# Differential attention: the squares of the projected q and k on VectorE, one turn behind their copy

**Trace summary.** The page is one execution under the profiler, slowest core; times in us unless marked ns, Lnnn a source line. Parts: engine busy times, 40 slices in busy tenths (PEclk is TensorE's granted clock), DMA queues, the critical chain, the costliest instruction groups (busy, mean ns, idle before and its releaser), DMA issues.

```text
span 1914.7 us, 36084 instructions; the slowest of 8 cores (1906.2 to 1914.7 us)
## 1 busy us (share of the span) xinstructions
PE 1812.6 (95%) x11492; PEld 891.0 (47%) x11492; DVE 1174.2 (61%) x2537; ACT 761.1 (40%) x1173; POOL 127.1 (7%) x175
## 2 busy tenths in 40 slices
PE   3599999999999999989999999999999999999998
PEld 1234444444434444455556555554444444444443
DVE  0567788878653782256666666664443666666666
ACT  5411111111185443678888888871146111111110
POOL 2000000000043110000000000000025000000000
PEclk7799999999999999999999999999999999999999
DMA  9955433371253040031100011106203112211104
GB/s 241 169 98 88 72 56 56 56 121 34 67 169 76 1 78 1 1 62 19 19 18 2 19 19 24 24 2 175 46 33 67 34 34 37 59 38 34 34 1 176
DMA packets 19809, 112.83 MB, mean 59 GB/s; under 512 B 2952, under 2 KB 4016, under 8 KB 11568
## 3 DMA queue, kind: packets, MB, share of 16 engines
q0 software_dynamic: 11184, 82.84, 23.6%
q1 hardware_dynamic: 8448, 27.69, 4.1%
HBM read 168.18 MB, written 16.78 MB: 97 GB/s over the span
## 4 chain that ended last, share of the span: by engine, by line
PE 83%; ACT 6%; issue 4%; DMA 3%; DVE 3%; POOL 0%; another core or an unknown queue 0%; ACTq 0%; DVEq 0%; POOLq 0%
PE psum L833 16%; PE psum L827 16%; PE psum L847 15%; PE psum L1004 5%; PE psum L1062 5%; PE psum L1038 4%; DMA arena<-wblob 3%; PE psum L1125 3%; PE psum L936 3%; PE psum L901 3%; PE psum L930 3%; ACT arena L1275 3%; PE psum L986 3%; PE psum L882 3%; PE psum L1108 2%
## 5 line engine op out<-in xcount | busy, mean ns | idle before, releaser
L1417 DVE SCALAR_TENSOR_TENSOR arena<-psum,arena 128x512 f32<-128x512 f32 x704 | 478.0, 742 | 0.4 <-PE psum L847 0.3
L1218 ACT ACTIVATE arena<-psum 128x512 f32<-128x512 f32 x176 | 104.9, 596 | 745.1 <-PE psum L827 745.1
L827 PE MATMUL psum<-arena 128*128 128x512 bf16 x1408 | 338.7, 383 | 16.8 <-ACT arena L1198 6.6
L847 PE MATMUL psum<-arena 128*128 128x512 bf16 x1408 | 335.9, 379 | 2.5 <-ACT arena L1171 0.9
L833 PE MATMUL psum<-arena 128*128 128x512 bf16 x1408 | 333.8, 380 | 0.0
L1275 ACT ACTIVATE arena<-psum 128x1024 bf16<-128x1024 f32 (+1 forms) x288 | 273.3, 975 | 76.6 <-PE psum L1038 74.3
L1406 DVE TENSOR_TENSOR arena<-arena,psum 128x512 bf16<-128x512 f32 x176 | 121.0, 688 | 289.7 <-PE psum L833 245.9
L827 PEld LDWEIGHTS psum<-arena 128*128 128x128 bf16 x1408 | 138.7, 99 | 189.9 <-issue 29.6
L847 PEld LDWEIGHTS psum<-arena 128*128 128x128 bf16 x1408 | 135.4, 98 | 175.5 <-issue 17.7
L833 PEld LDWEIGHTS psum<-arena 128*128 128x128 bf16 x1408 | 137.9, 98 | 166.4 <-issue 1.5
L1062 PE MATMUL psum<-arena 128*128 128x129 bf16 x2176 | 175.4, 220 | 2.2 <-DVE arena L1529 0.7
(11 more groups left out here) (118 smaller groups left out, 1737.0 us busy)
## 6 DMA issues: line engine op xcount, KB each, us to landing
arena<-wblob POOLq DMA_DIRECT2D x33, 1024.0 KB, 18.9
arena<-wblob POOLq DMA_DIRECT2D x21, 1536.0 KB, 12.8
arena<-xT POOLq DMA_DIRECT2D x4, 2048.0 KB, 20.0
xspill<-arena SPq DMA_DIRECT2D x4, 2048.0 KB, 7.0
arena<-xspill SPq DMA_DIRECT2D x4, 2048.0 KB, 20.1
outT<-arena SPq DMA_DIRECT2D x32, 256.0 KB, 2.4
arena<-wblob POOLq DMA_DIRECT2D x8, 768.0 KB, 7.3
arena<-ebscr SPq DMA_DIRECT2D x128, 4.0 KB
```

Of the source, the lines that this page charges most:

```text
L827: mm = pe.matmul(psum[:, j, :], wg[:, kc, j * 128:(j + 1) * 128], hb[T][:, kc, :], start=(kc == 0), stop=(kc == NCH - 1))
L847: mm = pe.matmul(psum[:, bank, :], wd[:, jj, d * 128:(d + 1) * 128], hid[:, jj, :], start=(jj == 0), stop=(jj == 1))
L1218: act.activation(fr[f].sg[key[2]][:], psum[:, key[2], :], AF.Silu).then_inc(s_silu[f], 1)
L1417: dve.scalar_tensor_tensor(xb[T][:, d, :], psum[:, fbank[f][("down", i, d)], :], ffn_hg[f][:, d:d + 1], xb[T][:, d, :], ALU.mult, ALU.add) ...
```

**Starting point.**

- time, median of 3 runs: 1915.64 us (1913.93 to 1915.9)
- profiled execution, its own time: 1916.26 us
- span of its slowest core: 1914.7 us
- spans of the 8 cores: 1906.2 to 1914.7 us
- PE (TensorE) busy: 1812.6 us, 95%
- DVE (VectorE) busy: 1174.2 us, 61%
- ACT (ScalarE) busy: 761.1 us, 40%

**Computes.**

```python
def rmsnorm(x):
    xf = x.astype(jnp.float32)
    return (xf * lax.rsqrt(jnp.mean(xf * xf, axis=-1, keepdims=True) + EPS)).astype(x.dtype)

def diff_attention(q, k, v, rel_table, q_g, k_g, lam, lam_init, sub_g):
    # q, k: (B,S,H,2,d) ; v: (B,S,H,2d)       H = 8, d = 64, S = 2048
    q = rmsnorm(q) * q_g
    k = rmsnorm(k) * k_g
    for i in range(s // Q_BLOCK):             # causal
        logits = jnp.einsum('bqhmd,bkhmd->bhmqk', qb, kb).astype(jnp.float32) * scale
        logits = logits + bias[None, :, None]
        logits = jnp.where(mask, logits, -jnp.inf)
        p = jax.nn.softmax(logits, axis=-1)
        attn = p[:, :, 0] - lam * p[:, :, 1]
        outs.append(jnp.einsum('bhqk,bkhe->bqhe', attn.astype(vb.dtype), vb))
    o = rmsnorm(o) * sub_g * (1.0 - lam_init)
    return o.reshape(b, s, ATTN_WIDTH)
```

**Patch.** ScalarE's squaring (`AF.Square`, float32 in, bfloat16 out) in turn t for the units copied in turn t-1 is removed. VectorE computes the same product with a `tensor_tensor` multiply of the copied tile with itself, in its turn t, behind the multiplications of the normalization and in front of that turn's copies. The buffers, the semaphores and the sums' turns are as before.

```diff
--- before.py
+++ after.py
@@ -1285,13 +1285,6 @@
                                    scale=1.0 / 64).then_inc(s_pln, 1)
                     act.wait_ge(s_pln, n + 1)
                     act.activation(plrb[n % 3][:], plrb[n % 3][:], AF.Exp, scale=-0.5).then_inc(s_plr, 1)
-            for kind, h, u in fill.get(t - 1, []):
-                if kind == "mm":
-                    n = 8 * h + u
-                    act.wait_ge(s_qf, n + 1)
-                    if n >= 3:
-                        act.wait_ge(s_pst, n - 2)
-                    act.activation(psqb[n % 3][:], qfb[n % 4][:], AF.Square).then_inc(s_psq, 1)
             if t - 3 in block_of:
                 q = block_of[t - 3]
                 ss = ssb[q % 4]
@@ -1590,6 +1583,13 @@
                         dve.wait_ge(s_S, 36 * (h - 1))
                     dve.scalar_tensor_tensor(qTs[h % 2][:, T * TB:(T + 1) * TB], qfb[n % 4][:], gqk[:, 0:1],
                                              plrb[n % 3][:], ALU.mult, ALU.mult).then_inc(s_qn, 1)
+            for kind, h, u in fill.get(t - 1, []):
+                if kind == "mm":
+                    n = 8 * h + u
+                    dve.wait_ge(s_qf, n + 1)
+                    if n >= 3:
+                        dve.wait_ge(s_pst, n - 2)
+                    dve.tensor_tensor(psqb[n % 3][:], qfb[n % 4][:], qfb[n % 4][:], ALU.mult).then_inc(s_psq, 1)
             for key in fill.get(t, []):
                 kind, h, u = key
                 if kind == "mm":
```

**After the run.** New time over old: 0.9959, so close to no change.

The changed kernel takes 1906.5 us against 1913.9 us (medians of 5 runs each on one chip): ratio 0.9959, 95% interval 0.9947 to 0.9971, that is 7.8 us less (5.6 to 10.1, from 1913.9 times the ratios). Its profiled execution has a span of 1905.0 us, where that of before had 1914.7.

A forecast was written before the change was run, and what follows sets the result against it. In attention TensorE was taken as 95% busy, its idle time of about 3 us a head being all that could be won. 7 x (1.4 - 0.5) = 6.3 us saved gave 1909.3 us from 1915.6, range 1901 to 1917 us.

The forecast's parts named there:

- the squares on ScalarE stood ahead of late exponentials: Attention, turns without a projection: TensorE needs only about 1 us, so a ScalarE square puts the next exponential late.
- The size of this relief: Attention: squares have 1.7 us a head on the chain of waits; 1.4 us a head was taken as coming back.
- the square in front of turn 18's division: VectorE, where a division follows next turn: no slack, a 0.68 us square delays TensorE's values; charged 0.5 us once a head.
- the other squares delay no division: VectorE in attention: the other squares precede no block directly, so nothing beyond 0.5 us a head was charged.
- The sum of 6.3 us: Seven heads, each 1.4 us relief less 0.5 us charge: 6.3 us saved, 1915.6 to 1909.3 us.
- the first head's squares: Gating stage, ahead of attention: moving the first head's eight squares changes little.
- The way to a slower kernel: VectorE late at two blocks a head (2 x 0.68 us), ScalarE returning only 0.6: 5.3 us more, 1921 us; slower 0.19.

**Why the prediction was right.**

The forecast was 6.3 us saved, 1915.6 to 1909.3 us; 7.8 us were saved by the ratio, with medians of 1913.9 and 1906.5 us. The main cause of the 7.8 us: with the change, ScalarE no longer makes its squares ahead of exponentials that TensorE's next scores wait for. That is worth 2.10 us a head: with nobody squaring at all, a head takes 57.29 us beside 59.39. VectorE's squares take back 0.77 us of it, as they delay two divisions a head; 58.06 us is left. The difference of 1.33 us, in seven heads, is 9.3 us of the traces, and 7.8 us (5.6 to 10.1) by the times.

- **That the squares on ScalarE stood ahead of late exponentials, and that this counted rather than ScalarE's load: right.** With all squares left on ScalarE and five of eight put into turns where it waits for scores anyway, a head took 57.92 us, 1.47 less, at the same ScalarE busy time (761.0 and 761.1 us).
- **The size of this relief, put at 1.4 us a head from the squares' share of the chain of waits (1.7 us): too small.** It measured 2.10. Seven of a head's eight squares had held up an exponential; without them seven of the gaps between exponentials were 0.2 to 0.5 us shorter, 3.1 us together, of which 0.84 came back at two later ones, where TensorE's own work set the time, and some 0.2 at the rest. The chain counts only squares that it runs through, once; it was a fair order of size and no upper bound.
- **That the square in front of turn 18's division, which had no slack, would cost TensorE's values: right in place, 0.60 us measured for a charge of 0.5.** The reciprocal started 0.85 us after the projection instead of 0.26.
- **That the other squares delay no division, as none directly precedes one: wrong.** The square of turn 25 used up the 0.40 us that VectorE had stood idle and reaches the division of turn 27 through the multiplications between them; it cost 0.17 us a head more. With VectorE squaring as well while ScalarE's squares stayed, the two places showed as 0.64 and 0.18 us, and the kernel took 0.39% longer than before.
- **The sum of 6.3 us: near, by two terms that were both too small.** Relief 2.1 for 1.4 and charge 0.77 for 0.5 leave 1.33 for 0.9 us a head. That the two errors partly cancel is luck; that the gain outweighs the charge is not.
- **That the first head's squares, made in the gating stage, change little: right.** From the first copy of that head's projection to attention's first exponential it took 85.92 us before and 85.85 after.
- **The way to a slower kernel (VectorE late at two blocks a head, 0.68 us each, only 0.6 us of relief): half of it happened.** VectorE was late at two blocks, but the second cost 0.17, and the relief was 2.10 us, three and a half times as large.

On VectorE's price: it took 688 ns for a square, 66 more than ScalarE's 622. The Trainium skill, "VectorE: DVE Perf Modes", section "The TRN2 errata", gives 691 ns as measured for a float32 add of two tensors of 512 elements; the trace agrees, for a multiply of one tile with itself into bfloat16. By this price alone nothing would be gained; what decided was which engine's queue had a waiter behind it.

Two squares postponed behind the division, still on VectorE, brought a head to 57.42 us, 0.64 less than with the change, which confirms that it was their place and not VectorE's load that cost. That is 0.13 us above the kernel without any square; nearly all of it stands at one of a head's 36 steps, and its cause stays open.

**What to carry to other kernels.**

Price an operation by what stands right behind it in its engine's order and who waits for that, and not by the engine's busy share: a square of 0.62 us on an engine 82% busy (49 of 60 us) cost up to 0.5 us ahead of an exponential and nothing in a turn where the engine waited for its input anyway. An engine with a third of its time idle can have stretches of several turns without any; look for the wait that ends last in the turns behind the new place, not only in the next. Before moving work to another engine, try the other turns of the engine that has it: here that brought as much as the move.

**What the runs showed of the hardware that was not expected.**

ScalarE and VectorE reading the same tile in the same turns did not slow each other: with both squaring, the two squares of a tile ran at the same time for more than 0.3 us on 33 of 64 tiles, and a square took 623 ns on ScalarE and 691 on VectorE, beside 622 and 688 alone. The traces of the changed kernel and of the one in which both engines square lack the same number of matmul records (11297 of 11492), so that their PE waits on projections and values are less sure than the marks of the other engines. In every traced execution exactly two of the eight cores lack these 195 records, so that another core of the same execution can be read instead.
